# Second attention layer of a two-layer encoder: order of the first scores, of the last heads' norms and of the output columns

### What does this kernel compute?

```python
D_MODEL, SEQ, CHUNK, Q_BLOCK, C_HEADS, C_HEAD_DIM = 1024, 256, 64, 128, 8, 64
...
def diff_attention(q, k, v, cos, sin, lam_q1, lam_k1, lam_q2, lam_k2, subln_g, lambda_init):
    ...
    q1, q2 = apply_rope(q1, cos, sin), apply_rope(q2, cos, sin)
    k1, k2 = apply_rope(k1, cos, sin), apply_rope(k2, cos, sin)
    ...
    def block(start, q1b, q2b):
        mask = chunk_causal_mask(start, s)
        p1 = masked_softmax(jnp.einsum('bhqd,bhkd->bhqk', q1b, k1) * scale, mask)
        p2 = masked_softmax(jnp.einsum('bhqd,bhkd->bhqk', q2b, k2) * scale, mask)
        a = p1 - lam * p2
        return jnp.einsum('bhqk,bhkd->bhqd', a.astype(v.dtype), v)
    o = sweep_query_blocks(block, (q1, q2))
    return rms_norm(o, subln_g) * (1.0 - lambda_init)
...
            qkv = hn @ w_in_odd[i]
            qc = to_heads(qkv[..., :C_WIDTH], C_HEADS)
            kc = to_heads(qkv[..., C_WIDTH:2 * C_WIDTH], C_HEADS)
            vc = to_heads(qkv[..., 2 * C_WIDTH:], C_HEADS)
            out_c = diff_attention(qc, kc, vc, ...)
            h = h + from_heads(out_c) @ w_out_odd[i]
            h = h + moe_swiglu(rms_norm(h, ffn_norm_g[layer]), w_router[i], w_gu_moe[i], w_down_moe[i])
    return rms_norm(h, final_norm_g)
```

### What does the change do?

The blocks of the first group of value columns (`in1` 4) are written out, and the scores of the first head (`scores(UNITS0)`) move from after them to between the two token tiles of their second weight tile. GpSimd still takes the power for all heads, but norms only heads 0 to 5; VectorE multiplies heads 6 and 7 by the power and the gain in one instruction for each tile, before it goes on to the next weight tile. Head 6 is transposed one block of the second output half earlier, and head 7 before the last block of rows 0 to 3 instead of after the first half's block 4. The rest of the output projection, before with its halves in turn, now does rows 4 to 7 of the first half and then of the second, with a signal after each; ScalarE's and VectorE's order of weight tiles follows. Four idle matmuls are put before the first head's transposes, two before those of heads 3 to 7.

```diff
--- before.py
+++ after.py
@@ -260,7 +260,7 @@
         s_rot, s_sqc, s_sub = sem("rotated_c"), sem("head_squares"), sem("heads_normed")
         s_prn = sem("probs_over_sum")
         c_t, c_hi, c_lo = sem("headT_full"), sem("headT_hi"), sem("headT_lo")
-        out1_full = sem("out1_first_half_full")
+        s_sub_last = sem("last_heads_normed")
         s_res = sem("residual_added")
         f_act, f_h, f_t, f_hhi, f_ht, f_d, f_add = [sem(n) for n in (
             "ffn_silu", "ffn_hidden", "ffn_hidT_full", "ffn_hidT_hi", "ffn_hidT_ready", "ffn_down_full", "ffn_down_added")]
@@ -737,8 +737,7 @@
             for hd in range(C_HEADS - 3, C_HEADS):
                 act.wait_ge(c_t, hd - (C_HEADS - 3) + 1)
                 nc.scalar.activation(xhi[:, hd, :], headT_bank(hd), ACT.Copy).then_inc(c_hi, 1)
-                if hd == C_HEADS - 3:
-                    upto(T_OUT1 + 3)
+            upto(T_OUT1 + 3)
 
             act.dma_start(gain[0][:], a["ffn_norm_g"][1:2, :].to_broadcast([P, D])).then_inc(s_gain[0], 16)
             act.dma_start(gain[1][:], a["final_norm_g"].rearrange("(a n) -> a n", a=1).to_broadcast([P, D])).then_inc(s_gain[1], 16)
@@ -936,6 +935,8 @@
                                        ALU.mult).then_inc(s_tab, 1)
             for hd in range(C_HEADS):
                 rsqrt(5 + hd, SUBLN + hd, TT, C_HEADS)
+                if hd >= C_HEADS - 2:
+                    continue
                 pool.wait_ge(s_rstd, RSTD[MIX1] + 1 + hd)
                 for t in range(TT):
                     head = xn[:, t, hd * C_DV:(hd + 1) * C_DV]
@@ -1320,18 +1321,24 @@
                 if 0 <= i - 1 < C_HEADS:
                     dve.wait_ge(s_sqc, i)
                     mean(SUBLN + i - 1, TT, C_DV, C_HEADS).then_inc(s_ms, 1)
-            upto(T_OUT1 + 2)
+            for hd in (C_HEADS - 2, C_HEADS - 1):
+                dve.wait_ge(s_rstd, RSTD[MIX1] + 1 + hd)
+                for t in range(TT):
+                    head = xn[:, t, hd * C_DV:(hd + 1) * C_DV]
+                    col = SUBLN + C_HEADS * t + hd
+                    last = dve.scalar_tensor_tensor(head, head, rstd[:, col:col + 1], g_sub, ALU.mult, ALU.mult)
+                last.then_inc(s_sub_last, 1)
             for hd in range(C_HEADS - 3, C_HEADS):
                 dve.wait_ge(c_hi, hd + 1)
                 dve.tensor_tensor(xlo[:, hd, :], headT_bank(hd), xhi[:, hd, :].bitcast(F), ALU.subtract).then_inc(c_lo, 1)
                 if hd == C_HEADS - 3:
-                    upto(T_OUT1 + 3)
+                    upto(T_OUT1 + 2)
             upto(T_MOE)
-            dve.wait_ge(out1_full, 1)
+            dve.wait_ge(s_used, T_OUT1 + 3)
             add_columns("out1", 0)
+            upto(T_MOE + 1)
             dve.wait_ge(s_used, T_OUT1 + 4)
             add_columns("out1", 1)
-            upto(T_MOE + 1)
             left_lo(5)
             rstd_of(FFN1)
 
@@ -1743,7 +1750,10 @@
 
             def headT(hd):
 
-                pe.wait_ge(s_sub, hd + 1)
+                if hd < C_HEADS - 2:
+                    pe.wait_ge(s_sub, hd + 1)
+                else:
+                    pe.wait_ge(s_sub_last, hd - (C_HEADS - 2) + 1)
                 for t in range(TT):
                     last = pe.transpose(headT_bank(hd)[:, t * P:(t + 1) * P], xn[:, t, hd * C_DV:(hd + 1) * C_DV], ident)
                 return last
@@ -1859,13 +1869,29 @@
                 for g in range(4):
                     transposes((name, g), [rotated[:, t, k * P:(k + 1) * P] for k in (2 * g, 2 * g + 1) for t in range(TT)])
 
-            def between_v0():
-                heads_transposed("kC", 2)
-
-            for c in range(5):
-                columns("in1", c, T_IN1 + 2 * c, left=None if c else halves(3), between=between_v0 if c == 4 else None)
+            def block_of(key, n, kb, width=CH):
+                last = three(bank(key), [x[:, kb, key[2] * P:(key[2] + 1) * P] for x in (xhi, xlo)],
+                             [x[:, kb % 4, :] for x in tile(n, 4, CH)], kb == 0, kb == KB - 1)
+                return last
+
+            for c in range(4):
+                columns("in1", c, T_IN1 + 2 * c, left=None if c else halves(3))
                 if c == 2:
                     heads_transposed("qC", 0)
+            for t in range(TT):
+                acquire(("in1", 4, t))
+            for b in range(2):
+                pe.wait_ge(s_lo, T_IN1 + 8 + b + 1)
+                for t in range(TT):
+                    for kb in range(4 * b, 4 * b + 4):
+                        last = block_of(("in1", 4, t), T_IN1 + 8 + b, kb)
+                    if (b, t) == (0, 1):
+                        last.then_inc(s_used, 1)
+                        heads_transposed("kC", 2)
+                    if (b, t) == (1, 0):
+                        wait_free(pe, ("kC", 0))
+                        scores(UNITS0)
+            last.then_inc(s_used, 1)
 
             v1_left = [(b, t, k) for b in range(2) for t in range(TT) for k in range(4)]
 
@@ -1890,7 +1916,6 @@
             pe.wait_ge(s_qkhi, 12)
             for g in range(4):
                 wait_free(pe, ("kC", g))
-            scores(UNITS0)
             v1_pieces(4)
             all_read(before_units1, (2, 3))
             scores(UNITS0 + 1)
@@ -1899,9 +1924,13 @@
                 i = u - UNITS0
                 if u + 2 < UNITS:
                     scores(u + 2)
+                if i >= 3 or i == 0:
+                    if i:
+                        pe.wait_ge(s_pT, u)
+                    keep_warm(2 if i else 4, PT_BANK)
+                if i:
+                    pe.wait_ge(s_pT, u)
                 pe.wait_ge(s_diff, i + 1)
-                if i >= 1:
-                    pe.wait_ge(s_pT, u)
                 for c in range(3):
                     last = pe.transpose(ps[:, PT_BANK, c * P:(c + 1) * P], diff[u % 2][:, c * P:(c + 1) * P], ident)
                 last.then_inc(s_ptf, 1)
@@ -1935,23 +1964,18 @@
             pe.wait_ge(s_pT, UNITS)
             headT(C_HEADS - 3).then_inc(c_t, 1)
             out1_block(1, 1)
-            out1_block(1, 2)
             pe.wait_ge(s_exp, UNITS)
             headT(C_HEADS - 2).then_inc(c_t, 1)
+            out1_block(1, 2)
+            headT(C_HEADS - 1).then_inc(c_t, 1)
             out1_block(1, 3).then_inc(s_used, 1)
-            pe.wait_ge(s_lo, T_OUT1 + 3)
-            pe.wait_ge(c_lo, 5)
-            out1_block(0, 4)
-            headT(C_HEADS - 1).then_inc(c_t, 1)
-            pe.wait_ge(s_lo, T_OUT1 + 4)
-            out1_block(1, 4)
-            for kb in range(5, KB):
-                pe.wait_ge(c_lo, kb + 1)
-                last = out1_block(0, kb)
-                if kb == KB - 1:
-                    last.then_inc(out1_full, 1)
-                last = out1_block(1, kb)
-            last.then_inc(s_used, 2)
+            for c in range(TT):
+                pe.wait_ge(s_lo, T_OUT1 + 3 + c)
+                for kb in range(4, KB):
+                    if c == 0:
+                        pe.wait_ge(c_lo, kb + 1)
+                    last = out1_block(c, kb)
+                last.then_inc(s_used, 1)
             left_operand(5, h, s_res, (6, 8))
             pe.wait_ge(s_wr, 2)
             for k in range(KB):
```

### What did one profiled run look like?

How to read it: one execution, slowest core, us unless ns; L and a number is a source line. 1 busy time by engine, 2 the same in 40 slices (tenths; PEclk the granted TensorE clock), 3 DMA queues, 4 the chain that set the end, 5 groups by cost and what they waited for, 6 DMA issues and landing times.

```text
span 1465.2 us, 18479 instructions
## 1 busy us (share of the span) xinstructions
PE 1419.6 (97%) x6669; PEld 1167.9 (80%) x6669; DVE 1155.9 (79%) x1036; ACT 942.4 (64%) x818; POOL 76.9 (5%) x100
## 2 busy tenths in 40 slices
PE   7999999999988999999999999999999999999996
PEld 6867888887776877888888888888888888888874
DVE  5565555567776698888888988889888888898896
ACT  5655434334464567777777777777777777777773
POOL 0300000000043100000000000000000000001000
PEclk9999999999989999999999999999999999999999
DMA  9603665554416579999999999999999999999992
GB/s 335 228 1 115 231 199 189 184 181 154 157 55 235 180 268 358 369 382 383 375 365 409 359 355 420 370 364 391 377 363 388 377 378 369 401 360 398 418 354 89
DMA packets 126717, 435.39 MB, mean 297 GB/s; under 512 B 9008, under 2 KB 13520, under 8 KB 112336
## 3 DMA queue, kind: packets, MB, share of 16 engines
q1 hardware_dynamic: 119216, 419.33, 76.7%
q0 software_dynamic: 3200, 11.54, 2.0%
q10 hardware_dynamic: 4256, 3.92, 0.8%
HBM read 426.89 MB, written 7.87 MB: 297 GB/s over the span
## 4 chain that ended last, share of the span: by engine, by line
PE 84%; issue 8%; DVE 4%; ACT 1%; DMA 1%; POOL 1%; DVEq 0%; POOLq 0%; SPq 0%; ACTq 0%
PE ps L1593 76%; PE ps L1607 2%; PE ps L2029 1%; DVE wlo L996 1%; DVE wlo L1494 1%; PE ps L1769 1%; DMA raw<-w_in_even 1%; PE ps L1623 1%; ACT whi L502 0%; DMA outputs<-y_f 0%; PE ps L1736 0%; POOL share L974 0%; PE ps L1761 0%; PE ps L2036 0%; PE ps L1798 0%
## 5 line engine op out<-in xcount | busy, mean ns | idle before, releaser
L1494 DVE TENSOR_TENSOR wlo<-raw,whi 128x2048 fp32r<-128x2048 f32 x330 | 750.8, 2290 | 108.7 <-ACT whi L781 107.7
L781 ACT ACTIVATE whi<-raw 128x2048 fp32r<-128x2048 f32 x330 | 630.5, 1918 | 205.1 <-PE ps L1593 203.6
L1593 PE MATMUL ps<-whi,xghi 128*128 128x512 f32 x896 | 354.4, 396 | 4.7 <-DVE wlo L1494 4.2
L1593 PE MATMUL ps<-whi,xglo 128*128 128x512 f32 x896 | 349.4, 390 | 0.0
L1593 PE MATMUL ps<-wlo,xghi 128*128 128x512 f32 x896 | 349.1, 390 | 0.0
L1593 PEld LDWEIGHTS ps<-whi,xghi 128*128 128x128 f32 x896 | 168.3, 188 | 45.7 <-DVE wlo L1494 11.6
L1593 PEld LDWEIGHTS ps<-whi,xglo 128*128 128x128 f32 x896 | 168.2, 188 | 35.8
L1593 PEld LDWEIGHTS ps<-wlo,xghi 128*128 128x128 f32 x896 | 168.4, 188 | 33.2
L1593 PE MATMUL ps<-whi,hehi 128*128 128x512 f32 x448 | 175.9, 393 | 1.7 <-DVE wlo L1494 1.6
L1593 PE MATMUL ps<-whi,helo 128*128 128x512 f32 x448 | 174.5, 389 | 0.0
L1593 PE MATMUL ps<-wlo,hehi 128*128 128x512 f32 x448 | 174.3, 389 | 0.0
(11 more groups left out here) (294 smaller groups left out, 1188.9 us busy)
## 6 DMA issues: line engine op xcount, KB each, us to landing
raw<-w_gu_moe SPq DMA_DIRECT2D x221, 1024.0 KB, 7.3
raw<-w_down_moe SPq DMA_DIRECT2D x112, 1024.0 KB, 7.2
raw<-w_gu_dense SPq DMA_DIRECT2D x22, 1024.0 KB, 5.1
raw<-w_in_odd SPq DMA_DIRECT2D x12, 1024.0 KB, 5.1
raw<-w_down_dense SPq DMA_DIRECT2D x11, 1024.0 KB, 5.0
raw<-w_in_even SPq DMA_DIRECT2D x6, 1024.0 KB, 14.6
raw<-w_out_even SPq DMA_DIRECT2D x4, 1024.0 KB, 9.0
raw<-w_out_odd SPq DMA_DIRECT2D x4, 1024.0 KB, 5.8
```

Source lines behind the costliest of these rows:

```text
L781: nc.scalar.activation(whi[n % SPLIT][:, :], src[:, :], ACT.Copy).then_inc(s_hi, 1)
L1494: dve.tensor_tensor(wlo[n % SPLIT][:, :], src[:, :], whi[n % SPLIT][:, :].bitcast(F), ALU.subtract).then_inc(s_lo, 1)
L1593: last = pe.matmul(out, left[l], right[r], start=start and i == 0, stop=stop and i == 2)
```

### What were the times without the change?

| what | value |
|---|---|
| median of 3 runs | 1467.08 us (1463.59 to 1468.41) |
| the profiled execution | 1466.93 us, span 1465.2 us |
| TensorE (PE) busy | 1419.6 us, 97% |
| VectorE (DVE) busy | 1155.9 us, 79% |
| ScalarE (ACT) busy | 942.4 us, 64% |
| GpSimd (POOL) busy | 76.9 us, 5% |
| mean granted TensorE clock | 0.992 |

### What was predicted before the run?

The prediction took the kernel around the change to be bound by chains through all engines, not TensorE's work. Its terms, -5.0 - 2.2 + 1.15 - 0.7 = -6.75 us, gave 1460.3 us, range 1455.5 to 1465.5.

### Did it help?

New time over old: 0.995, so faster.

The changed kernel takes 1459.65 us (median of 13 runs, 1458.13 to 1461.16); the kernel before, run beside it, 1466.9 us (median of 13, 1462.1 to 1470.33). The ratio is 0.995, with a 95% interval of 0.9943 to 0.9958. The profiled execution took 1458.13 us (span 1456.4 us, mean granted clock 0.998), the fastest of its 13; the other twelve had a mean granted clock of 0.995 to 0.997. So the two profiles differ by more (8.8 us of span) than the medians do (7.25 us).

The account below looks back on a forecast made before the run.

Parts of the forecast that it names:

- The largest term, head 7's norm: Output projection: VectorE norming heads 6 and 7 while idle removes TensorE's 2.74 us wait and slow matmuls; 5.0 us off.
- The split of a weight tile behind the projection: Chain to the router: ScalarE's 1.93 and VectorE's 2.29 us fit under TensorE's work; 2.2 of 4.2 us counted.
- The scores inside the value columns: Before the first head: scores come earlier, but VectorE's maxima still wait for the columns' end, now delayed; 1.15 us lost.
- The heads and the idle matmuls: In the heads: idle matmuls cost about 0.5 us where TensorE is full, may keep up the clock; 0.7 us won on balance.
- The way to the other side: Later start and added matmuls cost 3 us, clock falls elsewhere, expert stage loses the rest waiting for data; about 1468 us.

### Why was the prediction right?

The predicted time was 1460.3 us with a range of 1455.5 to 1465.5; 1459.65 us was measured, after 1466.9 us for the kernel before. The main cause is that VectorE instead of GpSimd norms the last two heads. Three of the forecast's four terms came out to within 0.2 us in the profiled execution; the fourth was too small by 2.1 us.

- **The largest term, head 7's norm: right, and the main cause.** The forecast was that VectorE norms heads 6 and 7 in time that was idle, that TensorE's wait of 2.74 us and the fall of the clock behind it go away, and that this and smaller waits give 5.0 us in the output projection. That stretch, from the first block of the second output half to the transposes for the router, fell from 22.64 to 17.83 us, by 4.81 us, and head 7's transposes wait for nothing. GpSimd's steps were slow because a VectorE subtraction ran beside them: the power took 2.77 us and the multiplies 2.91 us where they take 0.72 and 1.19 us alone (the rows of both engines stand in the last section). The clock's part was about the 1.7 us of the forecast: before, eight matmuls behind the wait came every 0.43 us instead of every 0.23, and the granted clock was 0.66 from 450 to 455 us; after, it was 1.00. With the two norms moved to VectorE in the old kernel and nothing else changed, the stretch fell to 18.58 us and the kernel took 1461.75 us beside 1467.74 us; with them put back on GpSimd in the new kernel it was 22.76 us and the kernel took 1463.87 us. So the norms are worth 4.06 us of this stretch in the old order of the projection and 4.93 us in the new one. The order adds 0.75 us once the norms are on VectorE, and nothing while they are on GpSimd (22.76 against 22.64 us).
- **The split of a weight tile behind the projection: right in size, with one step left out.** It was on the chain with 1.93 and 2.29 us, and 2.2 of these 4.2 us were counted, since the squares on ScalarE would end last next. The stretch from the router's transposes to the norm's multiply fell from 9.07 to 6.88 us, by 2.19 us, and the squares stand on the chain there with 2.08 us. With the output halves in turn again the stretch was 9.00 us and the kernel took 1463.07 us. But the forecast did not count the router's matmuls: before, they waited 2.80 us, ran at a granted clock of 0.84 and 0.82, and held up the norm's multiply by 0.74 us after its power was ready. So some 1.45 of the 2.19 us come from the squares and the power being ready earlier, and 0.74 from the router's matmuls no longer ending last; that the sum met the forecast to 0.01 us is luck.
- **The scores inside the value columns: right, a loss.** The forecast was 1.15 us lost, since the first maxima wait for the columns' end, which the scores delay. The first head's transposes came 20.45 us after the keys' transposes instead of 19.15: 1.30 us lost. With the scores back behind the columns it was 19.14 us. TensorE had finished the scores at 390.2 us, but VectorE took their maxima from 398.3 us on: it splits a weight tile first, and ScalarE rounds that tile only after it has copied out the columns, which ended at 393.0 us.
- **The heads and the idle matmuls: right sign, wrong size.** The step that failed is the 0.7 us "won on balance". The heads, from the first head's transposes to the first block of the second output half, took 33.36 us instead of 36.20, 2.84 us less. Without the 14 idle matmuls they took 36.32 us, and the kernel 1462.21 us, 2.6 us more than with them. Before, the clock was at its lower level for a while behind the first head and again between 420 and 427 us; after, it was 1.00 in every window from 385 to 475 us. The forecast doubted that a few idle matmuls would keep it up, and charged 0.5 us for them where TensorE is full; one pair of them, 0.52 us, is on the chain.
- **The way to the other side**, in which the expert stage takes the gain back by waiting for its weights, did not occur: from its first matmul to the end it took 975.51 us after 975.34 us. In three of the five changed kernels that were tried beside these two it took 1.4 to 2.0 us more, with a fall of the clock near 520 us.

The four measured differences sum to -8.5 us against the forecast -6.75; the medians differ by 7.25 us. The profiled execution of the changed kernel was the fastest of 13, 1.5 us under its median, and had the highest clock of them (0.998 against 0.995 to 0.997), so the sum of one profile can't be held against the median more closely than that. Where the clock fell in the other twelve is not on record. The median lies 0.7 us from the forecast although one term was 2.1 us too small; that it came so close is in part luck.

### What carries over to other kernels?

Before a short step is left to GpSimd at the end of a chain, look at what VectorE does beside it: here the same multiplies took 1.2 us alone and 2.6 to 2.9 us beside a subtraction with both inputs in SBUF, while VectorE did both heads in 1.29 us of idle time. When an output is made in halves, finishing one half first frees its weight tile early, so that ScalarE and VectorE split the next one while TensorE works on the second half; here 2.2 us, 0.7 of them by matmuls that no longer run slowly behind a wait. Work moved forward on one engine pays only if the engine that reads it can take it up earlier; a step put into a stretch whose end is waited for costs its own length (1.3 us here).

### What did the runs show of the hardware?

GpSimd's steps grow by nearly the time that they overlap with one of VectorE's subtractions, where the subtraction started first. From the timelines of the kernel before (VectorE, then GpSimd):

```profile
443.99 2.72 DVE L996 TENSOR_TENSOR wlo<-raw,whi 128x2048 fp32r<-128x2048 f32 x1 [1.64 <-ACT whi L502]
446.63 0.41 DVE L1326 TENSOR_TENSOR xlo<-ps,xhi 128x256 fp32r<-128x256 f32 x1
446.96 2.27 DVE L996 TENSOR_TENSOR wlo<-raw,whi 128x2048 fp32r<-128x2048 f32 x1
...
443.82 0.74 POOL L946 TENSOR_TENSOR xn<-xn,small_g 128x256 f32<-128x256 f32 x1
444.51 2.77 POOL L877 TENSOR_TENSOR rstd<-ms,minus_half 128x2 f32<-128x2 f32 x1
447.38 2.91 POOL L943 TENSOR_SCALAR xn<-xn,rstd 128x128 f32<-128x128 f32 x2
```

The power started inside the first subtraction (443.99 to 446.71 us) and ended 0.57 us after it; the multiplies started inside the second (to 449.23 us) and ended 1.06 us after it. With the norms back on GpSimd in the new kernel they again ended 1.06 us after the subtraction beside them (446.78 and 445.72 us). It works the other way too: the first subtraction started while GpSimd multiplied by the gain and took 2.72 us instead of 2.29. The Trainium skill, page "SBUF — State Buffer", section "Who interferes with whom", says that a VectorE instruction with two SBUF inputs contends with a GpSimd instruction that reads SBUF, and that the port pair they share is an exclusive lock for which issue order decides who blocks. These rows agree: what is left after the overlap is near the 0.72 and 1.19 us that the steps take alone. One pair of rows does not show it: with the norms back on GpSimd the power started at 443.36 us and the subtraction 0.08 us later, and neither was held up (0.72 and 2.28 us).

The same holds for VectorE's tiny steps in the router, and there it still lies on the chain. In the timelines of after (VectorE, then GpSimd), two operations on 16 elements take 1.91 and 2.34 us beside GpSimd's 4.78 us, where each takes 0.17 us a moment later:

```profile
465.83 1.91 DVE L1364 TENSOR_TENSOR rt<-logit,rs 128x16 f32<-128x16 f32 x1
467.77 2.34 DVE L1366 TENSOR_TENSOR rt<-rt,consts_sb 128x16 f32<-128x16 f32 x1
...
470.97 0.17 DVE L1364 TENSOR_TENSOR rt<-rt,rs 128x16 f32<-128x16 f32 x1
...
465.29 4.78 POOL L951 TENSOR_TENSOR tlo<-xn,thi 128x1024 fp32r<-128x1024 f32 x2 [2.49 <-ACT thi L749]
```

Whether moving that GpSimd step would give these 4 us was not tried.

The clock varied from execution to execution of nearly the same work. Ahead of the first head's transposes TensorE has two waits with the scores between them. With 0.43 and 1.95 us the clock fell (before), with 1.75 and 1.95 us too (no idle matmuls); with 1.74 and 0.97 us, parted by scores and four idle matmuls, it did not (after), and with 1.75 and 0.49 us it did (norms back on GpSimd), its fall lengthening the idle matmuls themselves (1.63 us for the four instead of 1.14). Behind the wait of 2.80 us ahead of the router's matmuls it fell in all three profiles that have it; behind the wait of 2.60 us in the expert stage it fell in three of seven. It fell once behind the router where the longest wait was 0.74 us. A fall cost 0.8 to 1.5 us in the heads and 3.9 us behind the router. The Trainium skill, page "TensorE: Matmul & The Clock Gate", section "What's actually happening", ties the clock to how busy TensorE has lately been; the profile in which the idle matmuls held it in the heads (1.00 with them, 0.59 to 0.72 without) agrees with that.
